# Token halves of each 128-row tile exchanged for heads 4 to 7 in a gated delta rule

### What is the reference?

```python
def gated_delta_rule(q, k, v, g, beta, S0, chunk):
    ...
    G = jnp.cumsum(g, axis=-1)
    decay = jnp.exp(jnp.where(causal, G[..., :, None] - G[..., None, :], -jnp.inf))
    kk = jnp.einsum('bhnid,bhnjd->bhnij', k, k)
    A = jnp.where(strict, beta[..., :, None] * kk * decay, 0.0)
    T = A + jnp.eye(chunk, dtype=A.dtype)
    W = lax.linalg.triangular_solve(T, (beta * jnp.exp(G))[..., None] * k, left_side=True, lower=True, unit_diagonal=True)
    U = lax.linalg.triangular_solve(T, beta[..., None] * v, left_side=True, lower=True, unit_diagonal=True)
    qk = jnp.einsum('bhnid,bhnjd->bhnij', q, k) * decay
    q_dec = q * jnp.exp(G)[..., None]
    k_dec = k * jnp.exp(G[..., -1:] - G)[..., None]
    g_tot = jnp.exp(G[..., -1])

    def step(S, xs):
        W_c, U_c, qk_c, qd_c, kd_c, gt_c = xs
        u = U_c - jnp.einsum('bhck,bhkv->bhcv', W_c, S)
        o = jnp.einsum('bhck,bhkv->bhcv', qd_c, S) + jnp.einsum('bhij,bhjv->bhiv', qk_c, u)
        S = gt_c[..., None, None] * S + jnp.einsum('bhck,bhcv->bhkv', kd_c, u)
        return S, o
```

### What does the change do?

For heads 4 to 7 the tokens 64 to 127 of a prompt tile now lie on partitions 0 to 63 and the tokens 0 to 63 on partitions 64 to 127. In the three 64x64 steps, heads 0 to 3 and 4 to 7 so use opposite parts of the array, and the heads are taken in turn (0, 4, 1, 5, ...). The exchange is made by the loads of gates, keys, values and queries (three DMAs each for one); the sums of the gates and the causal masks get exchanged forms for the second four heads, copies and the addition that went over 64 partitions of all heads are made for four heads each, and the gated norm puts the tokens back in three operations for one. The buffer of `turn_even` is shared with `work`. The sample tile stays as it was.

```diff
@@ -212,6 +212,30 @@
     return bank[:, :].rearrange("p (j g c) -> p g j c", g=2, c=HD)[:, g, :, :]
 
 
+HEAD_LOADS = 48
+
+
+def load_by_heads(sp, dst, src, first, signal, swapped):
+
+    turned = (CHUNK, 0) if swapped else (0, CHUNK)
+    sp.dma_start(dst[0:CHUNK], src[0:CHUNK, :, first:first + P]).then_inc(signal, 16)
+    for at, chunk in zip((0, CHUNK), turned):
+        sp.dma_start(dst[CHUNK:P, :, at:at + CHUNK], src[CHUNK:P, :, first + chunk:first + chunk + CHUNK]).then_inc(signal, 16)
+
+
+def early(h):
+
+    return slice(0, CHUNK) if h < HEADS // 2 else slice(CHUNK, P)
+
+
+def late(h):
+
+    return slice(CHUNK, P) if h < HEADS // 2 else slice(0, CHUNK)
+
+
+IN_TURN = (0, 4, 1, 5, 2, 6, 3, 7)
+
+
 def keys_stage(nc, ctx, io, stored, state, e_cum, kept):
 
 
@@ -254,7 +278,9 @@
     lane_t = m.sb("lane_t", [P, 80])
     rn, u = m.sb("rn", [P, HEADS, HD]), m.sb("u", [P, HEADS, HD])
     y_head = u
-    work, nn_even = m.sb("work", [P, HEADS, SMALL]), m.sb("nn_even", [P, HEADS, SMALL])
+    work = m.sb("work", [P, HEADS, SMALL])
+    nn_even = work
+    upper_turned, future_turned = m.sb("upper_turned", [P, P]), m.sb("future_turned", [P, P], F32R)
     gate, beta, cum = m.sb("gate", [P, 4, SMALL]), m.sb("beta", [P, HEADS]), m.sb("cum", [P, 2, HEADS])
     cum_row = m.sb("cum_row", [CUM_ROWS, P], F32R)
     norm_sum, norm_log = m.sb("norm_sum", [P, HEADS]), m.sb("norm_log", [P, HEADS])
@@ -270,6 +296,7 @@
     fr = [m.ps(f"fr{g}") for g in range(2)]
     one1, one2 = m.ps("one1"), m.ps("one2")
 
+    first_future = v[2][:, 0:2, :].rearrange("p h c -> p (h c)")
     first_pick = kd[0][:, :, :].rearrange("p h c -> p (h c)").rearrange("p (j c) -> p j c", c=P)
     names = """const_in x_in0 x_in1 raw_in0 raw_in1 own_in0 own_in1 own_in2 own_in3 own_in4 own_in5 own_in6 own_in7 zeroed h_out stats_halves stats_done log_done rstd_done shift_done
     norm_done gain_done h_done turned hi_done lo_done w_hi_done w_lo_done own_hi_done own_lo_done product_done
@@ -281,7 +308,7 @@
     keep_free sample_in last_steps last_ks last_rn_first last_rn last_nn_out last_nn_in last_y last_u last_scaled last_snew
     last_state""".split()
     s = {n: m.sem(n) for n in names}
-    CONST_DMAS, ZEROED = 11, 6
+    CONST_DMAS, ZEROED = 13, 6
     LANE_LOADS, LANES_IN = 16 * SHARES, 16 * (SHARES + 1)
     GATE_STEPS, CUM_COPIES = 5, 5
 
...
@@ -549,8 +576,11 @@
             sp.wait_ge(s["gate_steps"], 2 * (b + 1))
             sp.wait_ge(s["gate_exp"], 1 + GATE_STEPS * (b + 1))
             first, w = FRONT + block_first(b), block_width(b)
-            sp.dma_start(io["gates"][0:HEADS, first:first + w], gates[0:HEADS, 0:w]).then_inc(s["gate_out"], 16)
-            sp.dma_start(io["gates"][HEADS:2 * HEADS, first:first + w], gates[32:32 + HEADS, 0:w]).then_inc(s["gate_out"], 16)
+            half = HEADS // 2
+            for g in range(2):
+                for i, at_row in enumerate((g * half, SMALL + g * half)):
+                    to = (2 * g + i) * half
+                    sp.dma_start(io["gates"][to:to + half, first:first + w], gates[at_row:at_row + half, 0:w]).then_inc(s["gate_out"], 16)
 
         def store_rows(p):
 
...
@@ -725,7 +759,7 @@
 
         def turn_gates(f):
 
-            pe.wait_ge(s["gate_in_done"], 16 * (f + 1))
+            pe.wait_ge(s["gate_in_done"], HEAD_LOADS * (f + 1))
             if f:
                 pe.wait_ge(s["kd_done"], by(f - 1, 2))
                 pe.wait_ge(s["k_summed"], f)
@@ -734,9 +768,12 @@
         def sum_gates(f):
 
             pe.wait_ge(s["gates_copied"], by(f, 2))
-            pe.matmul(inv[:, 0:HEADS], upper, gate[:, 0, 0:HEADS], start=True, stop=True)
-            rows = gate[:, :, :].rearrange("p a c -> p (a c)")[:, 0:CUM_ROWS]
-            pe.matmul(inv[0:CUM_ROWS, P:2 * P], rows, upper, start=True, stop=True).then_inc(s["cum_full"], 1)
+            second = upper_turned[:, :] if f < SAMPLE else upper
+            rows = gate[:, :, :].rearrange("p a c -> p (a c)")
+            pe.matmul(inv[:, 0:4], upper, gate[:, 0, 0:4], start=True, stop=True)
+            pe.matmul(inv[:, 4:HEADS], second, gate[:, 0, 4:HEADS], start=True, stop=True)
+            pe.matmul(inv[0:64, P:2 * P], rows[:, 0:64], upper, start=True, stop=True)
+            pe.matmul(inv[64:CUM_ROWS, P:2 * P], rows[:, 64:CUM_ROWS], second, start=True, stop=True).then_inc(s["cum_full"], 1)
 
         def spread_gates(f):
 
@@ -744,9 +781,10 @@
             if f:
                 pe.wait_ge(s["at_done"], by(f - 1, 2))
             else:
-                pe.wait_ge(s["masks_copied"], 3)
+                pe.wait_ge(s["masks_copied"], 4)
             for g in range(2):
-                pe.matmul(heads4(fr[g]), ident_r[:, :], per_head(future_r[:, :], 4), start=True, stop=False)
+                mask = future_turned if g and f < SAMPLE else future_r
+                pe.matmul(heads4(fr[g]), ident_r[:, :], per_head(mask[:, :], 4), start=True, stop=False)
             for j in range(4):
                 for g in range(2):
                     rows = slice(64 * g, 64 * g + SMALL + HEADS)
@@ -755,7 +793,7 @@
 
         def turn_keys(f):
 
-            pe.wait_ge(s[f"kc_in{f % 3}"], 16 * (f // 3 + 1))
+            pe.wait_ge(s[f"kc_in{f % 3}"], HEAD_LOADS * (f // 3 + 1))
             pe.wait_ge(s["cum_copied"], by(f, CUM_COPIES))
             if f:
                 pe.wait_ge(s["v_done"], by(f - 1, 2))
@@ -765,7 +803,7 @@
 
         def turn_values(f):
 
-            pe.wait_ge(s["vc_in"], 16 * (f + 1))
+            pe.wait_ge(s["vc_in"], HEAD_LOADS * (f + 1))
 
             if f + 1 < TILES:
                 pe.wait_ge(s["cum_copied"], by(f + 1, CUM_COPIES))
@@ -822,28 +860,28 @@
         def solve_head(t):
 
             pe.wait_ge(s["rn_done"], by(t, 2))
-            for h in range(HEADS):
-                last = pe.matmul(one1[0:64, h * HD:h * HD + HD], nn[t % 2][0:64, h, :], rn[0:64, h, :], start=True, stop=True)
+            for h in IN_TURN:
+                last = pe.matmul(one1[early(h), h * HD:h * HD + HD], nn[t % 2][early(h), h, :], rn[early(h), h, :], start=True, stop=True)
             last.then_inc(s["y_head_full"], 1)
 
         def carry_over(t):
 
             pe.wait_ge(s["y_head_copied"], t + 1)
-            for h in range(HEADS):
-                last = pe.matmul(one2[64:P, h * HD:h * HD + HD], at[t % AT_RING][0:64, h, 64:P], y_head[0:64, h, :], start=True, stop=True)
+            for h in IN_TURN:
+                last = pe.matmul(one2[late(h), h * HD:h * HD + HD], at[t % AT_RING][early(h), h, late(h)], y_head[early(h), h, :], start=True, stop=True)
             last.then_inc(s["low_full"], 1)
 
         def solve_rest(t):
 
             pe.wait_ge(s["low_done"], t + 1)
-            for h in range(HEADS):
-                last = pe.matmul(one1[64:P, h * HD:h * HD + HD], nn[t % 2][64:P, h, :], rn[64:P, h, :], start=True, stop=True)
+            for h in IN_TURN:
+                last = pe.matmul(one1[late(h), h * HD:h * HD + HD], nn[t % 2][late(h), h, :], rn[late(h), h, :], start=True, stop=True)
             last.then_inc(s["y_full"], 1)
 
         def state_update(t):
 
             pe.wait_ge(s["u_done"], t + 1)
-            for h in range(HEADS):
+            for h in IN_TURN:
                 half = slice(64 * (h // 4), 64 * (h // 4) + 64)
                 last = pe.matmul(one1[half, (h % 4) * HD:(h % 4) * HD + HD], kd[t % 3][:, h, :], new_u(t)[:, h, :], start=True, stop=True)
             last.then_inc(s["snew_full"], 1)
@@ -1051,9 +1089,12 @@
 
         def copy_gates(f):
             dve.wait_ge(s["gate_full"], f + 1)
-            source = inv[:, 0:HEADS].unsqueeze(1).to_broadcast([P, 4, HEADS])
-            dve.tensor_copy(gate[:, :, 0:HEADS], source).then_inc(s["gates_copied"], 1)
-            dve.tensor_copy(beta[:, :], inv[:, HEADS:2 * HEADS]).then_inc(s["gates_copied"], 1)
+            turned = inv[:, 0:2 * HEADS].rearrange("p (g s h) -> p g s h", g=2, s=2)
+            for g in range(2):
+                hs = slice(4 * g, 4 * g + 4)
+                last = dve.tensor_copy(gate[:, :, hs], turned[:, g, 0, :].unsqueeze(1).to_broadcast([P, 4, 4]))
+            last.then_inc(s["gates_copied"], 1)
+            dve.tensor_copy(beta[:, :].rearrange("p (g h) -> p g h", g=2), turned[:, :, 1, :]).then_inc(s["gates_copied"], 1)
 
         def copy_sums(f):
 
@@ -1091,7 +1132,10 @@
             dve.wait_ge(s["decay_done"], by(f, 2))
             if f:
                 dve.wait_ge(s["kd_done"], by(f - 1, 2))
-            dve.tensor_copy(decay_end[:, :], keys_decay(f)[:, :, P - 1]).then_inc(s["end_copied"], 1)
+            for g in range(2):
+                hs, column = slice(4 * g, 4 * g + 4), CHUNK - 1 if g and f < SAMPLE else P - 1
+                last = dve.tensor_copy(decay_end[:, hs], keys_decay(f)[:, hs, column])
+            last.then_inc(s["end_copied"], 1)
             dve.wait_ge(s["end_copied"], f + 1)
             if f >= FIRST:
                 dve.wait_ge(s["low_full"], f - AT_RING + 1)
```

(51 more changed lines are left out.)

### Where does the old version spend its time?

One profiled execution on the slowest core, in us unless ns is written; L12 is line 12 of the kernel. 1 busy time (PEld: TensorE's weight loads), 2 busy tenths in 40 slices (PEclk: granted clock), 3 DMA queues, 4 the chain that ended last, 5 costly groups with the idle time before them and its releaser, 6 DMA issues. The chain is left out here.

```text
span 968.9 us, 19653 instructions; the slowest of 8 cores (953.3 to 968.9 us)
## 1 busy us (share of the span) xinstructions
PE 800.0 (83%) x7094; PEld 718.7 (74%) x7094; DVE 596.1 (62%) x1323; ACT 469.9 (49%) x1304; POOL 411.2 (42%) x1046
## 2 busy tenths in 40 slices
PE   0376988989999899988988988577676699999994
PEld 0275877878888788877878887566553599999994
DVE  4636675767778786765666756556433266665555
ACT  3436673555567666645664542155231265543331
POOL 2420067667688877887787871047100000000000
PEclk9987996998999999999898997778887599999997
DMA  8511445354344343435536355181000676566631
GB/s 203 169 66 64 104 110 100 89 110 106 90 108 100 76 103 101 100 91 138 141 85 197 76 147 150 34 292 52 21 13 5 199 224 189 178 193 176 175 108 45
DMA packets 130121, 114.48 MB, mean 118 GB/s; under 512 B 69324, under 2 KB 112244, under 8 KB 130024
## 3 DMA queue, kind: packets, MB, share of 16 engines
q1 hardware_dynamic: 110440, 110.86, 41.7%
q10 hardware_dynamic: 19584, 2.36, 1.6%
HBM read 93.54 MB, written 21.48 MB: 119 GB/s over the span
## 5 line engine op out<-in xcount | busy, mean ns | idle before, releaser
L1621 POOL TENSOR_TENSOR a_lane_t<-a_lane_a,a_lane_n 128x60 f32<-128x60 f32 (+24 forms) x511 | 176.8, 346 | 133.3 <-DMA a_lane_a<-scratch_at_lanes 94.1
L181 PE MATMUL a_product<-a_h_hi,a_w_hi 128*128 128x384 f32 (+4 forms) x544 | 199.9, 367 | 10.9 <-ACT a_gate_work L1413 5.5
L1623 POOL TENSOR_TENSOR a_lane_n<-a_lane_n,a_lane_t 128x60 f32<-128x60 f32 (+24 forms) x511 | 177.1, 347 | 40.0
L182 PE MATMUL a_product<-a_h_lo,a_w_hi 128*128 128x384 f32 (+4 forms) x544 | 182.2, 335 | 0.0
L183 PE MATMUL a_product<-a_h_hi,a_w_lo 128*128 128x384 f32 (+4 forms) x544 | 182.1, 335 | 0.0
L181 PEld LDWEIGHTS a_product<-a_h_hi,a_w_hi 128*128 128x128 f32 x544 | 110.3, 203 | 21.5 <-ACT a_gate_work L1413 6.0
L2529 DVE TENSOR_TENSOR c_w_lo<-c_raw,c_w_hi 128x1024 fp32r<-128x1024 f32 x64 | 78.5, 1226 | 63.7 <-ACT c_w_hi L2474 63.7
L182 PEld LDWEIGHTS a_product<-a_h_lo,a_w_hi 128*128 128x128 f32 x544 | 111.4, 205 | 0.1
L183 PEld LDWEIGHTS a_product<-a_h_hi,a_w_lo 128*128 128x128 f32 x544 | 110.9, 204 | 0.1
L1041 DVE SCALAR_TENSOR_TENSOR a_row<-a_pre,a_taps,a_row 128x384 f32<-128x384 f32 (+2 forms) x156 | 90.0, 578 | 10.7 <-ACT a_row L1396 6.4
L2474 ACT ACTIVATE c_w_hi<-c_raw 128x1024 fp32r<-128x1024 f32 x64 | 67.4, 1053 | 44.7 <-PE c_product L183 39.8
(11 more groups left out here) (281 smaller groups left out, 1754.1 us busy)
## 6 DMA issues: line engine op xcount, KB each, us to landing
c_raw<-in_w_ff SPq DMA_DIRECT2D x64, 512.0 KB, 3.7
a_lane_a<-scratch_at_lanes SPq DMA_DIRECT2D x72, 128.0 KB, 3.3
a_x<-in_x SPq DMA_DIRECT2D x16, 512.0 KB, 4.5
a_own_landed<-in_w_own SPq DMA_DIRECT2D x10, 512.0 KB, 6.4
a_raw<-in_w_kv SPq DMA_DIRECT2D x9, 512.0 KB, 5.6
k_kc<-scratch_proj SPq DMA_DIRECT2D x18, 256.0 KB, 4.4
a_vc<-scratch_proj SPq DMA_DIRECT2D x18, 256.0 KB, 3.7
scratch_proj<-a_row SPq DMA_DIRECT2D x8, 576.0 KB, 3.5
```

The source lines that it names most:

```text
L181: pe.matmul(out, w_hi, x_hi, start=first, stop=False)
L182: pe.matmul(out, w_hi, x_lo, start=False, stop=False)
L1621: pool.tensor_tensor(term, left, right, ALU.mult).then_inc(s["lane_steps"], 1)
L1623: pool.tensor_tensor(here, here, term, ALU.add).then_inc(s["lane_steps"], 1)
```

### What were the times without the change?

| | |
|---|---|
| time, median of 3 runs (lowest, highest) | 979.76 us (977.26, 982.78) |
| the profiled execution: time, span of the slowest core (core 1) | 970.66 us, 968.9 us |
| spans of the 8 cores | 953.3 to 968.9 us |
| busy in the span: PE, PEld, DVE, ACT, POOL | 800.0, 718.7, 596.1, 469.9, 411.2 us |
| busy from 300 to 400 us: PE, PEld, DVE, ACT, POOL | 92.90, 81.82, 77.90, 59.36, 79.98 us |
| busy from 650 to 969 us: PE, PEld, DVE, ACT, POOL | 265.41, 243.58, 166.32, 128.69, 24.15 us |
| granted clock of core 1 in the span, and from 300 to 400 us | 0.914, 1.00 |
| DMA packets; of these under 512 B | 130121; 69324 |

### What happened to the run time?

New time over old: 1.0115, so slower.

The changed kernel is slower: its median is 983.07 us (979.41 to 993.15, 12 runs) beside 976.48 us (967.43 to 987.37, 12 runs) for the kernel before, a ratio of 1.0115 with a 95% interval of 1.0086 to 1.0144. That is about 11 us. The medians are over all runs, while every ratio leaves out the slow ones, in which one die took longer at a lower granted clock or which lay over 1.5% above the fastest, so the two need not agree to the microsecond. A profiled execution of one kernel differs from the next by several us, so the times decide here and the traces explain.

The account below looks back on a forecast made before the run. TensorE was taken to set the delta stage's pace: 22 us saved less 4 us for gate sums is 18, 60% counted as 11, less about 2 for masks, copies and norm: 9 us faster, 971 us, between 962 and 981.

Parts of the forecast that it names:

- The three 64x64 steps drop from 1.14 to 0.70 us, 22 us less on TensorE: Delta stage, each tile: passes in opposite array parts save 0.44 us a step, times 3 steps and 17 tiles, 22 us.
- The state update, said to stay: TensorE work in the delta stage that alternates only its output half; no gain was counted for it.
- The gate sums cost 4 us more: Delta stage, TensorE: four matmuls for two add 0.25 us in each of 17 tiles, 4 us.
- TensorE sets the pace, busy 92.9 of 100 us; 60% of its saving counts: Delta stage, 150 to 610 us: TensorE is the limit, so 11 us of its net 18 us saving shorten the time.
- a discount on TensorE's gain: TensorE's waits for inverses or residue, 32 us in 21 waits, turn part of its gain idle; so 60% counted.
- The strongest way to the other side: the cut loads on the queue that carries the lanes make the inverses later, 988 us: Delta stage: three loads for one delay the inverses 1 us in each of 17 tiles, against a gain of 9.
- the chance of 0.12 for a slower kernel: Whole kernel: the prediction gave faster 0.63, same 0.25, slower 0.12.

### Why was the prediction wrong?

The prediction was 971 us, 9 us faster; measured was a ratio of 1.0115 (1.0086 to 1.0144), 983.07 us beside 976.48, outside of the range of 962 to 981.

- **The main cause.** Loading heads 4 to 7 with their token halves exchanged needs three DMAs for one, each over half of the partitions and two of them in 256-byte pieces. This way of loading is what made the kernel slower. With one DMA for each load, all other work of the change kept and only the tokens not exchanged, the loss was gone: 1.0006 (0.9967 to 1.0045). The cut alone, put into the kernel before with every token left in place, made that slower by a ratio of 1.0142 (1.0078 to 1.0206). A part of the changed kernel's loss is probably a lower granted clock on cores 0 to 3 (0.895 in its 12 runs, 0.908 on cores 4 to 7); its share is open.
- **"The three 64x64 steps drop from 1.14 to 0.70 us, 22 us less on TensorE".** Right: 0.68 us each, and 35.7 us on core 1 for 60.7. The state update, said to stay, fell as well, from 14.5 to 9.6 us for its main group.
- **"The gate sums cost 4 us more".** This term of the sum was too small: four matmuls for two took 26.8 us for 12.4 within the delta stage (8.0 + 7.2 + 6.4 + 5.2), 14 us more. It cost no time, for the reason of the next point.
- **"TensorE sets the pace, busy 92.9 of 100 us; 60% of its saving counts".** This is the step that failed. GpSimd sets the pace. It had 80 of 100 us busy, which was taken for room; but of its 46 us idle between 262 and 472 us only 7.4 were a wait for data, the others are the short gaps, some 0.08 us each, between instructions that need each other's results. 62 instructions at a spacing of 0.42 us are the 26 us of a tile's period. With only the alternation of the heads taken out again TensorE worked 21 us more and waited 18 us less for the inverses, and the time stayed at 983.01 us (ratio 1.0101, 1.0027 to 1.0174). With 12 of GpSimd's 31 elimination steps left out of each tile, the kernel before became faster, 0.9776 (0.9635 to 0.9918). TensorE's saving was worth not 60% but nothing that could be measured. The waits of 18.7 us for inverses in the kernel before were the sign of it: they were booked as a discount on TensorE's gain, where they name the engine that ends the period.
- **"The strongest way to the other side: the cut loads on the queue that carries the lanes make the inverses later, 988 us".** The loads were the loss, and 988 us was nearer than 971; the chance of 0.12 for a slower kernel was too small. The way through the queue is seen at one place, but not shown to be the cause. On core 2 GpSimd finished the first tile at 135.5 us for 136.3, but the store of its result was issued at 143.43 us for 138.16, behind key loads that held the queue 1.90 us for 0.42 and loads of GpSimd's input issued 3.8 us later; the core was 2.8 us late already before these loads. GpSimd's chain began 3.8 us later, ran its tiles in 2.2 us more and paused 2.5 us more: 8.4 us at its end, and 8.3 us where the MLP begins (means of the cores). That is not 1 us in every tile: the first three pauses grew from 11.7 to 17.2 us, the other thirteen together shrank from 14.7 to 11.6. Against this stands one execution of the kernel before with the change's cut alone: its queue was held as long (216.2 us of 460, for 216.5) and its first store came as late (8.0 us after the tile's end, for 8.6), but its chain ended at 576.5 us, 1.4 us before the kernel before's.
- **The number of DMAs is not what costs, by the times.** Three DMAs for one, cut by units over all partitions in rows of 512 bytes, gave 1.0024 (0.9993 to 1.0055) in the changed kernel and 1.0011 (0.9970 to 1.0052) in the kernel before, though in the one profiled execution of the latter, the slowest of its ten runs, GpSimd ended 8.8 us late. In the changed kernel the sync queue was held by issues for 198 us of 460 so, for 217 us in the change's cut and 153 us with one DMA for each load. The Trainium skill ("DMA: Bandwidth & Descriptors", Specifications) gives 512 bytes as the least transfer for full rate, with a read-modify-write below it. The loss with pieces of 256 bytes, and none that could be measured with 512, fits this, but doesn't single it out, since the cut with the pieces also went over half of the partitions. The same page (Rules for kernel authors) advises one transfer over 128 partitions and not two over halves of them, since both share the same DMA engines. The trace points the same way by another measure, the issue: a load of keys over 64 partitions holds the queue 0.58 us, over all 128 0.42.
- **Open:** how the loss reaches GpSimd's chain, and whether it comes from the longer issues, from the 11,810 packets more that the transfers make, or from the half of the partitions; the pieces and the halves were always tried together. Also open is whether TensorE's saving would show, and what sets the pace, once GpSimd is relieved: with 12 of 31 elimination steps left out, one DMA for each load and the alternation gave 0.9750 (0.9674 to 0.9825), the kernel before with these steps left out 0.9776 (0.9635 to 0.9918).

### What carries over to other kernels?

An engine that runs a chain of dependent short instructions can be full while its busy time says 80%: divide the stretch by the number of instructions and compare the result, times the chain's length, with the period. Before a gain on one engine is priced, ask which wait closes the loop; a wait that appears in half of the periods (here 8 waits in 17 tiles) may be no discount on the gain but the name of the engine that sets it. A new data layout is paid in how it is loaded: here loads over all partitions in rows of 512 bytes cost nothing that could be measured, even three for one, and loads over half of them with 256-byte pieces cost 1%, on the queue that also carries the critical round trip.

### What did the runs show of the hardware?

- fp32 passes of 64x64 start every 61 ns in one part of the array ((1.14 - 0.227) / 15) and every 30 ns when they alternate between two opposite parts ((0.68 - 0.229) / 15). The Trainium skill ("TensorEngine Tiling (Array Packing)", Key Properties) states that different tiles can load weights and multiply in parallel; the trace agrees, with a factor of two.
- Passes that use all 128 rows but alternate between the column halves gained too, which was not expected: the state update fell from 0.97 to 0.64 us for 16 passes, so from about 50 to 28 ns each.
- With the heads in order, 0 to 3 in one part and 4 to 7 in the other, the steps took 16.5 to 18.6 us for 17 tiles, where the kernel before, all in one part, took 19.4 to 21.1 and the alternating one 11.6 to 12.1.
- In these loads the time that a DMA's issue holds the sync queue goes with its shape and not with its bytes: 0.42 us for 256 KB over 128 partitions, 0.58 us for 128 KB over 64 partitions, 0.6 us for 64 KB in 256-byte pieces over 64 partitions, 0.47 us for each of three cut by units (1.41 us together).
